# Four keys of a page in one row, the weighed sum a slot later and the root ahead of the first copy in a paged decoder step

## What was changed

Host code now puts the column of ones into the cache itself and lays four neighbouring keys of a page side by side as one row, so that a page is 32 rows of 4 x 289 words. Such a row goes to one partition whole, and page j of a group takes partitions j, j+4, j+8 and so on. Before, a page was 128 rows of 288 words, a row to a partition. The order of keys within a group differs by this, and nothing else of what is computed. The loads of a group come one slot later, the weighed sum comes behind the first block's key products instead of ahead of them, the accumulation comes a slot later, and ScalarE's root comes ahead of the first block's copy.

```diff
--- before.py
+++ after.py
@@ -1942,7 +1942,8 @@
         need(sp, self.pv_done, gi - 2)
         for j in range(GP):
             page = sp.value_load(self.table[0:1, gi * GP + j:gi * GP + j + 1], min_val=0, max_val=NPHYS - 1)
-            sp.dma_start(self.pages[par][:, j, 1:PGW], self.I["cache"][ds(page, 1)].rearrange("a p c -> (a p) c")).then_inc(self.page_in[par], 16)
+            sp.dma_start(self.pages[par][j:P:GP].rearrange("p a c -> p (a c)"),
+                         self.I["cache"][ds(page, 1)].rearrange("a p c -> (a p) c")).then_inc(self.page_in[par], 16)
 
     def sync(self, main):
         sp = main.to(self.first - 6)
@@ -1952,7 +1953,7 @@
             self.load_group(sp, gi)
         for gi in range(1, DB * GROUPS):
             b, g, par, n, at, slot = self.group(gi)
-            sp = main.to(slot + PAGE_SLOTS + 1)
+            sp = main.to(slot + PAGE_SLOTS + 2)
             if gi + 2 < DB * GROUPS:
                 self.load_group(sp, gi + 2)
             if g == 0:
@@ -1969,9 +1970,6 @@
         g.memset(self.new_page[:, 0:1], 1.0)
         for s in range(2):
             g.memset(self.qropes[s], 0.0)
-        for par in range(3):
-            for j in range(GP):
-                g.memset(self.pages[par][:, j, 0:1], 1.0)
         g.drain().then_inc(self.zeroed, 1)
 
 
@@ -2056,8 +2054,6 @@
             if gi < last:
                 self.group_arrived(pe, gi, b, n, par)
                 self.transposes(pe, 0, at, par)
-            if gi >= 2:
-                self.weigh(pe, self.group(gi - 2)[3], gi - 2, (gi - 2) % 3)
             for j in range(5):
                 if j == 3:
                     pe = main.to(slot + 4)
@@ -2072,6 +2068,8 @@
                     if j + 1 < n:
                         self.transposes(pe, j + 1, at, par)
                     self.keys(pe, j, n, at, gi, b)
+                if gi >= 2 and j == 0:
+                    self.weigh(pe, self.group(gi - 2)[3], gi - 2, (gi - 2) % 3)
 
 
     def copy_page(self, act, j, at, par):
@@ -2127,10 +2125,10 @@
         for gi in range(last + 2):
             b, g, par, n, at, slot = self.group(gi)
             act = main.to(slot)
+            if 1 <= gi <= last:
+                self.root(act, self.group(gi - 1)[3], gi - 1)
             if gi < last:
                 self.copy_page(act, 0, at, par)
-            if 1 <= gi <= last:
-                self.root(act, self.group(gi - 1)[3], gi - 1)
             for j in range(5):
                 act = main.to(slot + KEY_AT[j])
                 if gi < last and j < n and j + 1 < n:
@@ -2229,11 +2227,12 @@
             dve = main.to(slot + 1)
             if 1 <= gi <= last:
                 self.scale(dve, self.group(gi - 1)[3], self.group(gi - 1)[4], gi - 1)
-            if gi >= 2:
-                self.accumulate(dve, gi - 2)
-                if self.group(gi - 2)[3] > GP:
-                    self.divide(dve, self.group(gi - 2)[0])
             for j in range(5):
+                if gi >= 2 and j == 0:
+                    dve = main.to(slot + 2)
+                    self.accumulate(dve, gi - 2)
+                    if self.group(gi - 2)[3] > GP:
+                        self.divide(dve, self.group(gi - 2)[0])
                 if 1 <= gi <= last and j == 3:
                     self.subtract(main.to(slot + 5), self.group(gi - 1)[3], gi - 1)
                 dve = main.to(slot + KEY_AT[j] + 1)
@@ -2504,6 +2503,7 @@
                         for d in range(KD)])
     keys = A["peer_keys"][0].reshape(2 * H, NK, P).transpose(0, 2, 1)
     peer_w = np.stack([np.concatenate([chunked(A["peer_w_q"][0][:, j * P:(j + 1) * P]), keys[j][:, None, :]], axis=1) for j in range(2 * H)])
+    cache = np.concatenate([np.ones((NPHYS, PAGE, 1), np.float32), A["cache_ckv"][0], A["cache_krope"][0]], axis=2)
     arrays = {
         "consts": consts, "xT": chunked(x.T), "x_tok": x, "cos": cos, "sin": sin, "spread": spread.astype(np.float32),
         "w_front": np.stack([chunked(front[:, j * P:(j + 1) * P]).reshape(P, D) for j in range(11)]),
@@ -2511,7 +2511,7 @@
         "w_uk": chunked(A["w_uk"][0].reshape(KL, H * DN)).reshape(P, 1024), "w_ukT": A["w_uk"][0].transpose(2, 1, 0),
         "w_uv": chunked(A["w_uv"][0].reshape(KL, H * DN)).reshape(P, 1024), "pool_lin": A["pool_lin_w"][0].transpose(1, 0, 2).reshape(P, G * P),
         "stateT": A["state_pool"][0].reshape(DB, STATE, G, P).transpose(3, 2, 0, 1),
-        "page_table": A["page_table"].reshape(1, DB * NPAGES), "cache": np.concatenate([A["cache_ckv"][0], A["cache_krope"][0]], axis=2),
+        "page_table": A["page_table"].reshape(1, DB * NPAGES), "cache": cache.reshape(NPHYS, PAGE // GP, GP * PGW),
         "w_merge": merge_w, "w_out": chunked(A["w_out"][0]), "norm2": np.tile(A["norm2_w"], (P, 1)), "w_peer": peer_w,
         "peer_u": A["peer_u"][0], "peer_v": A["peer_v"][0],
     }
```

## The program it belongs to

```python
def page_step(carry, phys):                       # for each of a sample's 32 pages
    m, l, acc = carry
    c_pg = ckv_pages[phys]                        # 128 keys x 256
    k_pg = mla_keys(c_pg, kr_pages[phys], p)      # rmsnorm([c_pg @ w_uk | rope key]) for each head
    s = jnp.einsum('bqhd,bthd->bhqt', q, k_pg).astype(jnp.float32) * SCALE
    return online_update(m, l, acc, s, c_pg), None
...
def online_update(m, l, acc, s, c):
    m_new = jnp.maximum(m, jnp.max(s, axis=-1))
    corr = jnp.exp(m - m_new)
    pr = jnp.exp(s - m_new[..., None])
    l_new = l * corr + jnp.sum(pr, axis=-1)
    acc_new = acc * corr[..., None] + jnp.einsum('bhqt,btc->bhqc', pr, c.astype(jnp.float32))
    return m_new, l_new, acc_new
...
u = p['peer_u'][ek]                               # 128 rows of 1024 for each token
v = p['peer_v'][ek]
a = jax.nn.gelu(jnp.einsum('td,ted->te', xk, u))
return jnp.einsum('te,ted->td', gk * a, v)
```

## The kernel as it stood

| what | before |
|---|---|
| time, median of three runs (lowest to highest) | 4053.88 us (4051.71 to 4096.28) |
| the profiled execution: its time, its span | 4075.76 us, 4073.9 us |
| busy: TensorE matmul, VectorE, ScalarE, GpSimd | 77%, 66%, 24%, 59% |
| mean transfer rate, bytes moved | 341 GB/s, 1387.36 MB |
| DMA packets, of them under 2 KB | 433,091, 119,146 |
| granted TensorE clock, mean | 0.857 |
| weighed sum's matmuls (L2032) | 528, first at 1956.5 us, last at 3444.9 us |

### Profiler output for the unedited kernel

One profiled execution on the slowest core, in us unless ns is written; L12 is line 12 of the kernel. 1 busy time (PEld: TensorE's weight loads), 2 busy tenths in 40 slices (PEclk: granted clock), 3 DMA queues, 4 the chain that ended last, 5 costly groups with the idle time before them and its releaser, 6 DMA issues.

```text
span 4073.9 us, 45046 instructions
## 1 busy us (share of the span) xinstructions
PE 3117.7 (77%) x13427; PEld 1627.6 (40%) x13427; DVE 2680.4 (66%) x6884; ACT 957.7 (24%) x1901; POOL 2414.0 (59%) x2196
## 2 busy tenths in 40 slices
PE   8898878977887889785778888778877885756345
PEld 5676434434433544342334434334433442523001
DVE  2316876664677566665778877778877887554653
ACT  1211221210132210200253334433443333000000
POOL 0003545665775566666666766667766677657766
PEclk9799978998997789897899888898988988677567
DMA  4456978999998799999899999889999899999999
GB/s 129 133 212 235 358 262 345 411 394 390 376 409 311 263 378 411 392 408 356 340 347 338 363 350 344 308 336 354 368 337 350 339 359 372 395 383 390 366 367 341
DMA packets 433091, 1387.36 MB, mean 341 GB/s; under 512 B 60809, under 2 KB 119146, under 8 KB 428562
## 3 DMA queue, kind: packets, MB, share of 16 engines
q0 software_dynamic: 313344, 1140.99, 73.5%
q1 hardware_dynamic: 119506, 243.49, 16.9%
HBM read 1354.17 MB, written 30.11 MB: 340 GB/s over the span
## 4 chain that ended last, share of the span: by engine, by line
PE 37%; POOL 14%; issue 14%; DVE 13%; DMA 11%; another core or an unknown queue 4%; ACT 3%; DVEq 2%; SPq 0%; ACTq 0%; POOLq 0%
POOL arena L1687 14%; DMA arena<-in_peer_v,arena 7%; PE ps L1758 7%; PE ps L2001 6%; DVE arena L1800 4%; PE ps L776 4%; PE ps L985 3%; DMA arena<-in_w_peer 2%; PE ps L1078 2%; PE ps L993 2%; PE ps L2032 1%; PE ps L942 1%; PE ps L1034 1%; PE ps L919 1%
## 5 line engine op out<-in xcount | busy, mean ns | idle before, releaser
L1687 POOL DMA_INDIRECT arena<-in_peer_v,arena x1088 | 1204.6, 1107 | 940.2 <-PE ps L1758 586.1
L1800 DVE CUSTOM_DVE_ANT_0 arena<-arena 128x1024 f32<-128x1024 f32 x1088 | 1319.3, 1222 | 509.2 <-DMA arena<-in_peer_u,arena 409.4
L1687 POOL DMA_INDIRECT arena<-in_peer_u,arena x1088 | 1207.8, 1110 | 696.2 <-DVEq L1623 335.2
L1758 PE MATMUL ps<-arena 128*32 128x512 f32 x4352 | 687.5, 716 | 364.3 <-DMA arena<-in_peer_v,arena 318.6
L2001 PE MATMUL ps<-arena 128*128 128x512 f32 x1056 | 575.7, 672 | 88.4 <-issue 65.7
L1758 PEld LDWEIGHTS ps<-arena 128*32 128x32 f32 x4352 | 144.7, 123 | 748.3 <-issue 729.6
L2001 PEld LDWEIGHTS ps<-arena 128*128 128x128 f32 x1056 | 199.0, 210 | 271.6 <-issue 259.8
L2157 DVE TENSOR_REDUCE arena<-arena 128x8 f32<-128x512 f32 x264 | 180.6, 684 | 167.2 <-issue 81.9
L1078 PE MATMUL ps<-arena 128*128 128x384 f32 (+2 forms) x896 | 246.7, 428 | 45.4 <-DMA arena<-in_w_peer 43.1
L2096 ACT ACTIVATE arena<-ps 128x512 f32<-128x512 f32 x264 | 158.2, 599 | 466.3 <-PE ps L2001 283.2
L2009 PEld LDWEIGHTS ps<-arena 128*128 128x128 f32 x1056 | 174.0, 207 | 149.3 <-issue 148.6
(11 more groups left out here) (235 smaller groups left out, 3770.2 us busy)
## 6 DMA issues: line engine op xcount, KB each, us to landing
arena<-in_w_merge SPq DMA_DIRECT2D x32, 1536.0 KB
arena<-in_w_peer SPq DMA_DIRECT2D x64, 576.0 KB
arena<-in_cache SPq DMA_DIRECT2D x256, 144.0 KB
arena<-in_peer_u,arena POOLq DMA_INDIRECT x1088
arena<-in_peer_v,arena POOLq DMA_INDIRECT x1088
arena<-in_w_front SPq DMA_DIRECT2D x33, 512.0 KB
arena<-in_w_out SPq DMA_DIRECT2D x24, 512.0 KB
arena<-s_dram SPq DMA_DIRECT2D x68, 128.0 KB
```

The source lines that it names most:

```text
L1687: self.nc.gpsimd.indirect_dma_start(out=ring[:, slot, :], out_offset=None, in_=self.I[table], in_offset=bass.IndirectOffsetOnAxis(ap=self. ...
L1758: mm = self.nc.tensor.matmul(self.acc[32 * j:32 * j + 32, n, :], self.diag[:, (q0 + j) // 16 % DIAGS, (q0 + j) % 16, :], self.v_ring[:, (q ...
L1800: self.nc.vector.tensor_tensor_reduce(out=u, in0=u, in1=self.xrep[jg % self.XBUF], scale=1.0, scalar=0.0, op0=ALU.mult, op1=ALU.add, accum ...
```

## Timing with the edit

The kernel now needs 0.86% more time.

The changed kernel is slightly slower: 4119.19 us (median of 38 runs, 4098.08 to 4138.49) beside 4086.34 us for the kernel before in the same comparison (4046.44 to 4113.02), a ratio of 1.0086 with a 95% interval of 1.0068 to 1.0104. The profiled execution took 4109.97 us, its span 4108.1 us (before 4073.9).

The account below looks back on a forecast made before the run. The prediction took in-order engines stopping behind each other to bound the paged stage. Two waits, 67 us and 32 us, partly overlapping or coming back, were counted as a 55 us gain, giving 4000 us, between 3958 and 4052.

Parts of the forecast that it names:

- What bounds the stage: Paged stage: in-order engines stopping behind each other set the pace; DMA at 0.93 is the ceiling, about 90 us over the stage.
- The root ahead takes away the scale's wait: ScalarE, paged stage: the root's table load runs while the page is transposed, removing VectorE's wait, 32 us over 64 groups.
- The weighed sum, a slot later, lets TensorE work through its wait: TensorE, paged stage: the sum behind the first key product covers the wait for ScalarE's exponentials, 67 us over 64 groups.
- The strongest way to the other side: First copy waits behind the root, TensorE's keys with it: 1.6 us per group, about 100 us, 4155 us; slower by over 2%: 0.07.
- The long rows of four keys save 14 us of transfer time, off the path: Page loads: a row of four keys saves some 50 ns of a load, 14 us in 256 loads, off the path.

## Afterwards

### Why the prediction was wrong

The forecast was 4000 us, between 3958 and 4052, from the 4053.88 us first measured before: a gain of 1.3%, counted as 55 us from two waits that were to go away, one for the weighed sum's exponentials and one for the root. The changed kernel lost 0.9%.

The main cause of the slowdown is the root that stands ahead of the first block's copy on ScalarE, once the weighed sum no longer fills the time until that copy. The whole change took 1.0086 of the time before; with the root alone put back behind the copy it took 0.9946, which is 1.4% less (1.1% by a second measurement of the change, 1.0055) and faster than before. With the root behind the copy, but four useless ScalarE copies in its old place, it took 1.0113. In the trace TensorE's wait for the drain behind that copy was 159.5 us in 1400 us of the stage with the change, 58.3 us with the root back and 164.6 us with the useless copies. A second condition is the new page layout: with the old page rows alone put back, the kernel took 1.0015, as long as before, and there the root ahead costs only 0.5% (1.0015 against 0.9964 with the late sum alone).

- *What bounds the stage.* Said: in-order engines that stop behind each other, not the transfers. Right: the DMA's share fell from 0.93 to 0.91 when the stage became slower, and VectorE idled 1.3 us ahead of the dot products of gathered rows, before 13.0.
- *The root ahead takes away the scale's wait, a gain of 32 us.* This step failed, and it turned the sign: the root ahead cost 45 to 57 us (1.1% to 1.4%). The wait shrank as said (29.9 to 12.4 us in 1400 us of the stage), but little hung on it: with the sum in its old slot and the new rows of four keys, the kernel took 1.0052 with the root ahead and 1.0068 without. The copy that was delayed for it had no such room once the sum came late. The root ahead had been expected to load its table while the page is being transposed; in the group looked at in the trace, the page was transposed 4 us before, and the 1.28 us of the load and 0.32 us of the root stood on the path.
- *The weighed sum, a slot later, lets TensorE work through its wait, a gain of 67 us.* This term was too large. The wait of 62.1 us ahead of the sum did go to 0.0, but the first key product needs the first copy, and on ScalarE that copy stands behind the very exponentials for which the sum had waited. So with the late sum alone the wait came back ahead of the transposes (53.7 to 134.1 us) and of VectorE's accumulation (7.3 to 37.8 us), and TensorE idled 279 us of 1400 where it had idled 281. That kernel took 0.9964 of the time before, a gain of about 15 us; on the long rows the late sum gained 1.2%, about 50 us (0.9946 against 1.0068).
- *The strongest way to the other side.* It was this one: the first copy behind the root, 1.6 us in each of 64 groups, about 100 us, 4155 us. The mechanism was right, but it costs only where the sum comes late, and then 45 to 57 us; the late sum gave some of that back.
- *The long rows of four keys save 14 us of transfer time, off the path.* The transfer time was about right: in the changed kernel a page packet of 4,624 bytes took 209 ns on average, four of 1,152 bytes before 4 x 57 = 228 ns, so 8,192 rows save 19 ns each on 16 engines, about 10 us. That it makes no difference was wrong: with the long rows alone, all else as before, the kernel took 1.0068 of the time. With the same layout fetched in pieces of 1,156 bytes it took 1.0106, with the ones column from memory in the old layout 0.9985. So the layout of four keys to a partition costs, and neither the length of the packet nor the larger cache does.

How the layout costs is open. With the rows alone pages don't land later (8.3 us ahead of the first transposes, about 7.5 us before), the gathers take no longer (by the packet records 4.7 us in the median from issue to last packet, in both), and VectorE's instructions don't either: its dot product has a mean of 1219 ns with the rows alone and 1220 before, its key sum 684 in both. The last fits what the Trainium skill says in "SBUF — State Buffer", section "SBUF: two separate sides", that the ports of the engines and those of the DMA don't contend with each other. The traces, one execution of each kernel, show only that the waits between the engines grow in sum (TensorE idles 304 us of 1400 with the rows alone, 281 before); no run here separates that further. Nor is it explained why the late sum gains 1.2% on the long rows and 0.4% on the old ones.

The 1.28 us of the root's table load agree with the Trainium skill, "ScalarE activation tables: per-element evaluation and per-set limits", section "What a function is on this engine", which gives 1283 ns for a change of table set; the root's 58 loads in 1400 us of the stage took 1283 ns on average.

### What to carry to other kernels

When a wait is taken away from an in-order engine by moving the instruction behind the next piece of work, look at what that next piece waits for: if it is something that another in-order engine does later than the thing first waited for, much of the wait only changes its name, and the work that used to fill the time until then is lost as cover. Here, with the sum a slot later alone, the 62.1 us ahead of it went, some 80 came ahead of the transposes and 30 ahead of the accumulation, and the kernel gained 0.4%. Two reorderings that each look free can cost together: here the root ahead of the copy made no difference beside the long rows with the sum in its old slot (1.0052 against 1.0068), and cost 1.1% to 1.4% with the sum a slot later. Where three small parts are changed at once, time the parts, and some pairs of them, before judging any.

### What the runs showed of the hardware

Page loads of nearly the same bytes to 32 partitions at every fourth place, four keys to each, made the kernel 0.7% (one packet of 4,624 bytes to a partition) and 1.1% (four of 1,156 bytes) slower than loads to 128 partitions, although the long packets took less time for a byte (207 ns for 4,624 bytes against 57 ns for 1,152) and the pages landed no later (the last packet of a group 8.3 and 8.0 us ahead of its use, about 7.5 before). Useless ScalarE work of some 1.6 us a group, on an engine that is busy 39% of the stage with the root back, made the difference between 0.9946 and 1.0113. And in one group of the changed kernel TensorE had idled for 6.24 us when its next key products ran at a granted clock of 0.50, the lower level of 1.2 GHz: four of them took 3.01 us, at a granted 1.00 in the kernel before 1.88.
